# ScalarE instead of VectorE writes the diagonals with minus the maximum, and pieces leave PSUM in their own step

## The edit

ScalarE writes the diagonals, in the step of the maximum, as an activation of the identity with minus the maximum as scale; VectorE's reduction waits until the diagonal four maxima earlier is written, as it uses the same column of `nm`. In MLA each piece is taken out of PSUM one step earlier. In FOX each piece is taken out one step earlier, the maxima run ahead by 5 steps instead of 4, and the splits of q, k and the bias are moved in their tables.

```diff
-    AV_LAG, MLA_LEAD, FOX_LEAD = 2, 5, 4
+    AV_LAG, MLA_LEAD, FOX_LEAD = 2, 5, 5
...
-    FOX_OUT = {6: "v", 8: "vt", 15: "q", 22: "k"}
+    FOX_OUT = {5: "v", 7: "vt", 14: "q", 21: "k"}
...
-    FOX_ACT = {2: ("q", 1), 4: ("k", 1), 5: ("v", 1), 12: ("q", 2), 15: ("v", 2), 18: ("k", 2)}
-    FOX_DVE = {1: ("bias", 1), 3: ("q", 1), 5: ("k", 1), 6: ("v", 1), 12: ("bias", 2), 13: ("q", 2), 16: ("v", 2), 19: ("k", 2)}
+    FOX_ACT = {2: ("q", 1), 3: ("k", 1), 5: ("v", 1), 13: ("q", 2), 15: ("v", 2), 17: ("k", 2)}
+    FOX_DVE = {2: ("bias", 1), 3: ("q", 1), 4: ("k", 1), 6: ("v", 1), 14: ("bias", 2), 15: ("q", 2), 16: ("v", 2), 18: ("k", 2)}
...
     # ScalarE
-        parts = {3: latent_q_nope, 4: latent_q_high, 5: latent_kv, 6: latent_k_high, 7: latent_v_high}
+        parts = {2: latent_q_nope, 3: latent_q_high, 4: latent_kv, 5: latent_k_high, 6: latent_v_high}
...
+            def diagonal(h, i):
+                n = 8 * h + i
+                act.wait_ge(mx_free, M + n + 1)
+                if i % 4 == 0 and h > 0:
+                    act.wait_ge(st_done, T + N_HT * h - (8 if i == 0 else 0))
+                act.activation(dgs[:, i // 4, i % 4 * P:(i % 4 + 1) * P], ident, ACT.Identity,
+                               scale=nm[:, n % 4:n % 4 + 1]).then_inc(dg_ready, 1)
...
                 if 0 <= step < heads * N_HT:
                     high_part(step)
+                mh, mi = maximum_of(step, lead, heads) if step >= -lead else (None, None)
+                if mh is not None:
+                    diagonal(mh, mi)
                 if last_of_chunk(done, heads):
                     inverse_sum(done)
...
     # VectorE
-        parts = {3: latent_rope, 5: latent_q_low, 7: latent_k_low, 8: latent_v_low}
+        parts = {2: latent_rope, 4: latent_q_low, 6: latent_k_low, 7: latent_v_low}
...
             def maximum(h, i):
                 n = 8 * h + i
                 dve.wait_ge(mx_done, M + n + 1)
+                if n >= 4:
+                    dve.wait_ge(dg_ready, M + n - 3)
                 dve.tensor_reduce(nm[:, n % 4:n % 4 + 1], ps[:, 0, 0:(i + 1) * P], AX.X, ALU.max, negate=True).then_inc(mx_free, 1)
-
-            def diagonal(h, i):
-                n = 8 * h + i
-                dve.wait_ge(mx_free, M + n + 1)
-                if i % 4 == 0 and h > 0:
-                    dve.wait_ge(st_done, T + N_HT * h - (8 if i == 0 else 0))
-                dve.tensor_scalar(dgs[:, i // 4, i % 4 * P:(i % 4 + 1) * P], ident, nm[:, n % 4:n % 4 + 1],
-                                  None, ALU.mult).then_inc(dg_ready, 1)
...
                 if mh is not None:
                     maximum(mh, mi)
-                    diagonal(mh, mi)
```

More of the change, by code:

```diff
@@ L1459, in latent_v_high, with softmax @@
             copy(v1[h % 2][:, :, 0:64], ps[:, 1, :].rearrange("p (k f) -> p k f", k=8)[:, :, 64:P]).then_inc(vh_ready, 1)
-        parts = {3: latent_q_nope, 4: latent_q_high, 5: latent_kv, 6: latent_k_high, 7: latent_v_high}
-        def softmax(heads, sums):
-            T, G = t.take("tiles", heads * N_HT), t.take("sums", 2 * heads)
+        parts = {2: latent_q_nope, 3: latent_q_high, 4: latent_kv, 5: latent_k_high, 6: latent_v_high}
+        def softmax(heads, lead, dgs, sums):
+            T, M, G = t.take("tiles", heads * N_HT), t.take("maxima", 8 * heads), t.take("sums", 2 * heads)
+            def diagonal(h, i):
[5 more added lines that the diff above has]
+                               scale=nm[:, n % 4:n % 4 + 1]).then_inc(dg_ready, 1)
             def of_chunk(u):
@@ L1519, in _ @@
             parts[i](0)
-        tile, send = softmax(MLA_HEADS, inv)
-        for step in range(MLA_HEADS * N_HT + AV_LAG + 5):
+        tile, send = softmax(MLA_HEADS, MLA_LEAD, dg, inv)
+        for step in range(-MLA_LEAD, MLA_HEADS * N_HT + AV_LAG + 5):
             h, i = divmod(step, N_HT)
             tile(step)
-            if h + 1 < MLA_HEADS and i in parts:
+            if step >= 0 and h + 1 < MLA_HEADS and i in parts:
                 parts[i](h + 1)
@@ L1561, in fox_out @@
             out_.then_inc(fpiece_free, 1)
-        fox_tile, fox_send = softmax(2 * FOX_PAIRS, finv)
+        fox_tile, fox_send = softmax(2 * FOX_PAIRS, FOX_LEAD, fdg, finv)
         fox_base = t.now("tiles") - 2 * FOX_PAIRS * N_HT
@@ L2040, in latent_v_low, with softmax @@
                 v1[h % 2][:, :, 0:64]).then_inc(vl_ready, 1)
-        parts = {3: latent_rope, 5: latent_q_low, 7: latent_k_low, 8: latent_v_low}
-        def softmax(heads, lead, dgs, sums, sent):
+        parts = {2: latent_rope, 4: latent_q_low, 6: latent_k_low, 7: latent_v_low}
+        def softmax(heads, lead, sums, sent):
             T, M, G = t.take("tiles", heads * N_HT), t.take("maxima", 8 * heads), t.take("sums", 2 * heads)
@@ L2092, in _ @@
             parts[i](0)
-        tile, weighted = softmax(MLA_HEADS, MLA_LEAD, dg, inv, 32)
+        tile, weighted = softmax(MLA_HEADS, MLA_LEAD, inv, 32)
         for step in range(-MLA_LEAD, MLA_HEADS * N_HT + AV_LAG + 2):
@@ L2127, in _ @@
         dve.memset(fv1[1][:, :, 64:P].bitcast(F32), 1.0).then_inc(fox_ready, 1)
-        fox_tile, fox_weighted = softmax(2 * FOX_PAIRS, FOX_LEAD, fdg, finv, 160)
+        fox_tile, fox_weighted = softmax(2 * FOX_PAIRS, FOX_LEAD, finv, 160)
         fox_base = t.now("tiles") - 2 * FOX_PAIRS * N_HT
```

## The computation

```python
def causal_block_attention(q, k, v, scale, log_f_cum=None):
    ...
        s = jnp.einsum('bqhd,bkhd->bhqk', q_i, k,
                       preferred_element_type=jnp.float32) * scale
        if log_f_cum is not None:
            s = s + (args[2][..., None].astype(jnp.float32) - f_t[:, :, None, :].astype(jnp.float32))
        q_pos = i * BLOCK_Q + jnp.arange(BLOCK_Q)
        mask = key_pos[None, :] <= q_pos[:, None]
        s = jnp.where(mask, s, -jnp.inf)
        p = jax.nn.softmax(s, axis=-1)
        return jnp.einsum('bhqk,bkhd->bqhd', p.astype(v.dtype), v)
```

## Where the time went without the edit

| | before |
|---|---|
| median of three runs | 3508.05 us |
| the profiled execution, its time | 3512.91 us |
| its span | 3511.1 us |
| TensorE matmul busy | 3110.1 us (89%) |
| VectorE, ScalarE busy | 1818.8 us (52%), 1112.7 us (32%) |
| MLA steps, 2400 to 2450 us: TensorE, VectorE, ScalarE busy of 50 us | 47.08, 37.04, 26.17 |
| MLA steps, 2500 to 2550 us: the same | 45.34, 34.81, 30.26 |
| FOX steps, 3050 to 3100 us: the same | 48.06, 36.02, 24.38 |
| FOX, last pair, 3250 to 3300 us: the same | 38.99, 36.63, 29.57 |

### Profiler output for the unedited kernel

One profiled execution on the slowest core, in us unless ns is written; L12 is line 12 of the kernel. 1 busy time (PEld: TensorE's weight loads), 2 busy tenths in 40 slices (PEclk: granted clock), 3 DMA queues, 4 the chain that ended last, 5 costly groups with the idle time before them and its releaser, 6 DMA issues.

```text
span 3511.1 us, 36546 instructions
## 1 busy us (share of the span) xinstructions
PE 3110.1 (89%) x14486; PEld 2558.9 (73%) x14486; DVE 1818.8 (52%) x1996; ACT 1112.7 (32%) x1688; POOL 1097.7 (31%) x426
## 2 busy tenths in 40 slices
PE   5888789999999999999697898799967679999897
PEld 4666568887878888888586777677756557788786
DVE  5788843112252444444666434677754656766543
ACT  2666720001131000000232223455542324544411
POOL 2111024444434444444245332111113122212152
PEclk9999999999989999999797998999988799999998
DMA  2000021112101111111012121100021110000131
GB/s 94 19 30 25 18 90 49 48 48 79 59 25 48 49 49 52 49 48 48 30 60 102 37 72 51 72 31 25 31 114 36 60 36 25 31 31 31 55 114 66
DMA packets 44570, 178.98 MB, mean 51 GB/s; under 512 B 4672, under 2 KB 5696, under 8 KB 43392
## 3 DMA queue, kind: packets, MB, share of 16 engines
q1 hardware_dynamic: 32976, 119.89, 10.7%
q10 hardware_dynamic: 11440, 56.89, 4.1%
HBM read 147.40 MB, written 29.36 MB: 50 GB/s over the span
## 4 chain that ended last, share of the span: by engine, by line
PE 75%; DVE 13%; ACT 6%; issue 5%; POOL 1%; DMA 0%; ACTq 0%; DVEq 0%; POOLq 0%; SPq 0%
PE ps L456 50%; PE ps L994 5%; PE aux L905 3%; PE ps L844 2%; PE ob L482 2%; PE ps L889 2%; PE ps L556 1%; PE ob L924 1%; PE aux L907 1%; PE ob L927 1%; PE ob L925 1%; PE aux L585 1%; DVE zb L1743 1%; DVE acc L1648 1%; PE ps L576 1%
## 5 line engine op out<-in xcount | busy, mean ns | idle before, releaser
L413 POOL TENSOR_TENSOR wh<-raw,con 128x1024 fp32r<-128x1024 f32 x211 | 513.6, 2434 | 2353.4 <-PE ps L456 1528.2
L415 POOL TENSOR_TENSOR wl<-raw,wh 128x1024 fp32r<-128x1024 f32 x211 | 583.9, 2767 | 16.6
L456 PE MATMUL ps<-hh,wh 128*128 128x512 f32 x1696 | 536.0, 398 | 36.6 <-DVE hl L1623 23.7
L456 PE MATMUL ps<-hl,wh 128*128 128x512 f32 x1696 | 530.1, 394 | 0.0
L456 PE MATMUL ps<-hh,wl 128*128 128x512 f32 x1696 | 529.3, 394 | 0.0
L456 PEld LDWEIGHTS ps<-hh,wh 128*128 128x128 f32 x1696 | 321.1, 192 | 109.4 <-issue 29.5
L456 PEld LDWEIGHTS ps<-hl,wh 128*128 128x128 f32 x1696 | 323.9, 191 | 69.0
L456 PEld LDWEIGHTS ps<-hh,wl 128*128 128x128 f32 x1696 | 323.1, 191 | 68.6
L1477 ACT ACTIVATE px<-aux 128x512 f32<-128x512 f32 (+3 forms) x288 | 141.7, 492 | 362.9 <-PE aux L909 272.8
L1623 DVE TENSOR_TENSOR px_l<-px,px_h 128x512 fp32r<-128x512 f32 (+3 forms) x288 | 184.6, 641 | 120.3 <-ACT px_h L1483 119.0
L1865 DVE TENSOR_TENSOR y_t<-y_t,ps 128x1024 f32<-128x1024 f32 x120 | 146.4, 1220 | 174.6 <-PE ps L456 174.6
(11 more groups left out here) (339 smaller groups left out, 6035.2 us busy)
## 6 DMA issues: line engine op xcount, KB each, us to landing
raw<-wall SPq DMA_DIRECT2D x211, 512.0 KB, 3.5
spill_x<-x_t ACTq DMA_DIRECT2D x2, 4096.0 KB, 12.1
spill_out<-ot ACTq DMA_DIRECT2D x16, 512.0 KB, 2.6
go<-spill_out ACTq DMA_DIRECT2D x16, 512.0 KB, 4.2
xold_t<-spill_x ACTq DMA_DIRECT2D x2, 4096.0 KB, 16.0
x_t<-xt SPq DMA_DIRECT2D x8, 512.0 KB, 8.6
spill_o<-op ACTq DMA_DIRECT2D x4, 1024.0 KB, 3.9
o_all<-spill_o ACTq DMA_DIRECT2D x2, 2048.0 KB, 11.4
```

Source lines behind the costliest of these rows:

```text
L413: pool.tensor_tensor(wh[:, s, :, :], raw[:, s, :, :], ones.unsqueeze(1).broadcast_to([P, KT, P]), ALU.mult).then_inc(w_high, 1)
L415: pool.tensor_tensor(wl[:, s, :, :], raw[:, s, :, :], wh[:, s, :, :].bitcast(F32), ALU.subtract).then_inc(w_split, 1)
L456: m = pe.matmul(ps[:, w, a:b], lw[:, sl, k, :], r[:, i, a:b], start=(i == 0 and j == 0), stop=(i == len(ks) - 1 and j == 2))
```

## On the chip

The kernel needs nearly the same time, 0.23% less.

After the change the kernel takes 3498.38 us, the median of 18 runs (3496.24 to 3505.80), against 3508.05 us before; the ratio is 0.9977 with a 95% interval of 0.9970 to 0.9983. Where it went is read from the two attention stages, each taken from its first to its last scores matmul in one profile of each kernel. First the busy time in these windows after the change; the columns are the window, its length, and the busy time of TensorE, its weight loads, VectorE, ScalarE and GpSimd, then the granted clock as a share of full speed, and the DMA. The first row is MLA, the second FOX.

What follows compares the result with a forecast made beforehand. TensorE was taken to set the pace in both attentions, so only its idle time could be won: 3508 - 23 (first attention) - 12 (second) + 1 (diagonals on ScalarE) = 3474 us, between 3455 and 3494, with chance 0.83 for faster.

Steps and rivals of the forecast that it cites:

- 12 us were to be won: Second attention (FOX): of 16.4 us TensorE waits for the maximum's reduction and a chunk's last diagonal, 12 us come back.
- three waits of TensorE for pieces: First attention (MLA): waits for kvf, qf and ka_h copies, 9.9, 7.9 and 7.7 us over 11 heads; about 23 back.
- the sum: Whole kernel: 3508 - 23 (first attention) - 12 (second attention) + 1 (diagonals on ScalarE) = 3474 us.
- The diagonals on ScalarE: Both attentions: 192 diagonals added to ScalarE at 0.28 us each, 2.2 us a head; 1 us in all for waiting.
- ScalarE's room: ScalarE busy 26 to 30 of 50 us in the first attention, fewer in the second, so it can take the diagonals.
- The strongest way to the other side: ScalarE tied to VectorE's lag: 0.3 us in each of 192 maximum steps, 58 against 35 us won, 3531 us; slower: 0.11.
- the range that was stated: Whole kernel after the change: between 3455 and 3494 us, around the predicted 3474 us.

## Afterwards

### Why the prediction was wrong

The main cause: in FOX TensorE needs VectorE's reduction of the next pair's first maximum one step earlier, and VectorE cannot deliver it earlier. In VectorE's order the split of that pair's k (a cast and a subtraction that make its parts) stands in front of the reduction, as it did before, and this split, moved a step earlier too, now runs while GpSimd splits the next weights, so that its cast takes 2.74 us and not 0.69 us. Counted from the start of GpSimd's work, the reduction begins after 7.69 us, against 7.63 us before the change, but TensorE is free for the next maximum after 3.83 us, against 6.70 us before. TensorE then stands still for 4.1 to 4.3 us at four of the five changes of pair and 2.7 us at the last, and runs at half its clock for about 3 us behind three of these waits and about 6 us behind the other two. FOX lost 12.2 us where 12 us were to be won. Putting that split behind the reduction, one step later and nothing else, took the FOX stage from 410.7 to 389.1 us and the kernel from 3498.38 to 3477.93 us. Shortening GpSimd's work instead, with the split where it was, took the stage to 386.2 us. The kernel became faster at all only because MLA won more (19.7 us) than FOX lost.

Point by point:

- In MLA three waits of TensorE for pieces, 25.5 us, were to go, and about 23 us to come back. Right in mechanism, a little large: the stage became 19.7 us shorter, and with the pieces put back to their old steps it was 349.0 us again, against 349.2 us before. A new wait of about 1 us a head for a reduction, 11.4 us in all, had not been in the sum. Of the 19.7 us only 14.1 us are idle time, the 25.5 us less the new wait; that the result came as near to 23 us as it did owes 5.6 us to busy time, which the sum did not hold, and is in part luck.
- In FOX the maxima, run ahead by 5 steps and not 4, were to bring back 12 of the 16.4 us that TensorE waits for the reduction and for the last diagonal of a chunk. This step failed, in sign: 12.2 us were lost. (The 16.4 us were read up to 3260 us and leave out most of the last pair; over the whole stage the two waits held 22.4 us.) With this timing and the diagonals left on VectorE the stage was still 8.8 us longer than before (407.3 against 398.5 us). I counted what an earlier maximum spares TensorE and not whether VectorE can make it earlier. What stands in the way was in the trace before: VectorE's instructions stretched by GpSimd (a diagonal took 1.82 us there, and I did not ask which instruction the next stretch would hit), and a split of k directly in front of the first reduction. The wait for the last diagonal did go; the wait for the reduction rose from 8.6 to 24.1 us. With the split of k moved, the stage came out 9.4 us shorter than before the change.
- TensorE's clock was in no term. Behind the long waits, at a granted clock of 0.50, its pairs of matmuls took 1.05 to 1.16 us instead of 0.62 to 0.68 us; the FOX stage had a mean granted clock of 0.97 against 1.00, and 1.00 again with the split moved. Of the 12.2 us lost, 8.15 us are busy time of TensorE and only 4.05 us are added idle time.
- The diagonals on ScalarE were to cost 1 us in all. That fits MLA, where with the pieces in their old steps moving them changed the stage by 0.2 us. It is wrong for FOX: with the maxima 4 steps ahead and the old tables, the diagonals alone cost 8.4 us (398.5 to 406.9 us); with the maxima 5 steps ahead, giving them back to VectorE won 3.4 us (410.7 to 407.3 us). How much of the 8.4 us is the diagonal itself and how much is the pieces behind it was not separated. ScalarE's room, put as larger in FOX, was not so in its last pair, where ScalarE was busy 29.57 of 50 us, as in MLA. A diagonal took 0.403 us, not 0.28 us as the exponential of that size that I took for a price. The Trainium skill, page "ScalarE: Activation LUTs", section "What ACT_TABLE_LOAD costs", says that an operand per partition adds about 93 ns to an activation; the trace agrees in kind, with 0.12 us more for the diagonal, whose scale is such an operand, though the exponential also reads PSUM where the diagonal reads SBUF, so that the two effects are not separated here.
- The strongest way to the other side was that ScalarE, tied to VectorE's reductions, makes the exponentials late in every step, 58 us in all. The size did not come about: with the split of k moved behind the reduction, ScalarE still waited 75 times for a reduction, 66.2 us in all, and the FOX stage was 9.4 us shorter than before the change. The 8.4 us above show that moving the diagonals was not free all the same.

With its FOX timing mended the change gives 3477.93 us, inside the range that was stated. The mended timing alone, with the diagonals left on VectorE, was not run, so what the diagonals on ScalarE cost or bring there is not shown.

### What to carry to other kernels

When a piece of work is moved a step earlier, read what stands in front of it on the engine that must do it, in that engine's order, at the new time; a dependency that is met is not enough on an engine that runs its instructions in order. In this kernel it paid to put short work that another engine waits for (a reduction of 0.29 us) in front of long work that nobody needs yet (a split that is first read five steps later). Where VectorE and GpSimd work side by side, look up when GpSimd's bursts fall, since moving VectorE's work moves it into or out of them: here the cast of k took 2.74 us inside one and 0.69 us outside.

### What the runs showed of the hardware

A wait of 4.2 us on TensorE cost more than its length. The granted clock was 1.00 ahead of it and 0.50 for the 3.15 us behind it: the pairs of matmuls behind it took 1.16, 1.06 and 1.05 us where 0.68 and 0.62 us are usual; the three pairs lasted 2.66 us from their start to the next instruction's (3020.42 to 3023.08 us) against 1.44 us for the three that begin at 3024.76 us; behind waits of 0.25 and 0.88 us, with the split of k moved behind the reduction, they took 0.67 us at a clock of 1.00. While GpSimd ran two instructions of 2.40 and 2.69 us that split weights, VectorE's cast of 0.69 us took 2.74 us and a subtraction of 0.69 us took 2.29 us; with GpSimd's two cut to 0.46 us each, the same two took 0.69 and 0.89 us. Cutting GpSimd's work short was worth 24.5 us in the FOX stage with the change and 6.6 us before it: what a contention costs depends on which instruction it meets.
